# A PEER decoder step: seven gather slots in place of eight, and query weights in two transfers per head

**Profiler page.** How to read it: one execution, slowest core, us unless ns; L and a number is a source line. 1 busy time by engine, 2 the same in 40 slices (tenths; PEclk the granted TensorE clock), 3 DMA queues, 4 the chain that set the end, 5 groups by cost and what they waited for, 6 DMA issues and landing times.

```text
span 1650.3 us, 21351 instructions
## 1 busy us (share of the span) xinstructions
PE 1230.2 (75%) x6384; PEld 569.4 (34%) x6384; DVE 1211.0 (73%) x2911; ACT 692.3 (42%) x1991; POOL 861.6 (52%) x1127
## 2 busy tenths in 40 slices
PE   7998887766776776776976757676767677768665
PEld 6876655321233343322422313232323232323110
DVE  3768866888878777677788786767677767767776
ACT  3222125644444444343454653434344443434444
POOL 0355204755656656465577555655555555555552
PEclk9999999877788888777988787777777776777666
DMA  7321579999999999999999999999999999999996
GB/s 217 118 91 58 131 226 374 388 418 419 417 418 396 408 415 417 417 418 413 355 420 419 416 420 416 420 413 420 416 419 412 412 409 405 409 413 415 417 419 272
DMA packets 109171, 605.52 MB, mean 367 GB/s; under 512 B 22632, under 2 KB 25192, under 8 KB 42496
## 3 DMA queue, kind: packets, MB, share of 16 engines
q0 software_dynamic: 74880, 545.29, 80.6%
q1 hardware_dynamic: 34160, 58.86, 10.9%
q10 hardware_dynamic: 16, 0.02, 0.0%
HBM read 600.94 MB, written 3.19 MB: 366 GB/s over the span
## 4 chain that ended last, share of the span: by engine, by line
DMA 45%; PE 22%; DVE 14%; POOL 6%; ACT 5%; issue 4%; DVEq 3%; SPq 1%; POOLq 0%
DMA arena<-in_uv,arena 44%; PE ps L1002 8%; DVE arena L1938 7%; PE ps L615 4%; POOL arena L2181 4%; DVEq L1385 3%; DVE arena L1388 3%; PE ps L953 3%; PE ps L687 3%; POOL arena L2180 2%; PE ps L972 2%; DVE arena L1394 1%; ACT arena L1315 1%; PE ps L666 1%; ACT arena L1311 1%
## 5 line engine op out<-in xcount | busy, mean ns | idle before, releaser
L1002 PE MATMUL ps<-arena 128*64 128x512 f32 x2048 | 693.2, 786 | 302.6 <-ACT arena L1315 301.6
L1938 DVE CUSTOM_DVE_ANT_0 arena<-arena 128x1024 f32<-128x1024 f32 x520 | 639.2, 1231 | 303.6 <-DMA arena<-in_uv,arena 286.3
L2181 POOL DMA_INDIRECT arena<-in_uv,arena x520 | 588.5, 1132 | 87.0 <-POOL arena L2180 19.3
L2180 POOL TENSOR_TENSOR arena<-arena 1x1 f32<-1x1 f32 x520 | 201.0, 387 | 546.8 <-PE ps L1002 463.3
L1309 ACT ACTIVATE arena<-arena 128x1 f32<-128x1 f32 x520 | 105.2, 202 | 710.6 <-DVE arena L1938 708.6
L1002 PEld LDWEIGHTS ps<-arena 128*64 128x64 f32 x2048 | 132.5, 163 | 736.9 <-ACT arena L1315 645.4
L1315 ACT ACTIVATE arena<-arena 128x64 f32<-128x64 f32 (+1 forms) x520 | 181.5, 349 | 17.0
L1311 ACT ACTIVATE arena<-arena 128x1 f32<-128x1 f32 x520 | 153.2, 295 | 16.9
L953 PEld LDWEIGHTS ps<-arena 128*128 128x128 f32 x1024 | 131.5, 211 | 38.3 <-issue 37.2
L615 PE MATMUL ps<-arena 128*128 128x264 f32 (+1 forms) x608 | 142.2, 388 | 2.8 <-ACT arena L1086 1.7
L953 PE MATMUL ps<-arena 128*128 128x128 f32 x1024 | 137.6, 298 | 1.8 <-DVE arena L1467 1.8
(11 more groups left out here) (155 smaller groups left out, 821.8 us busy)
## 6 DMA issues: line engine op xcount, KB each, us to landing
arena<-in_win SPq DMA_DIRECT2D x38, 512.0 KB, 3.6
arena<-in_wqk SPq DMA_DIRECT2D x60, 256.0 KB, 7.9
arena<-in_wout SPq DMA_DIRECT2D x24, 512.0 KB, 5.7
arena<-in_uv,arena POOLq DMA_INDIRECT x520, 15.0
arena<-in_xp SPq DMA_DIRECT2D x4, 512.0 KB, 6.5
out_yp<-arena SPq DMA_DIRECT2D x4, 512.0 KB
arena<-in_wqk SPq DMA_DIRECT2D x15, 128.0 KB, 8.2
arena<-in_const SPq DMA_DIRECT2D x1, 832.0 KB, 7.5
```

What stands on the lines that cost most here:

```text
L1002: last = mm(ps[64 * c:64 * c + 64, b + s % 2, :], diag[:, s % 8, :], ring[:, SLOT_OF[k], D + 512 * c:D + 512 * c + 512], start=(s < 2 and ...
L1938: v.tensor_tensor_reduce(out=here, in0=here, in1=row, scale=1.0, scalar=0.0, op0=MUL, op1=ADD, accum_out=hsel[:, u % 2, s:s + 1]).then_inc ...
L2180: pool.tensor_tensor(carrier[:, 1:2], carrier[:, 0:1], carrier[:, 0:1], ALU.add).then_inc(S["carried"], 1)
L2181: pool.indirect_dma_start(out=ring[:, SLOT_OF[k], :], out_offset=None, in_=a["uv"][:, :], in_offset=bass.IndirectOffsetOnAxis(ap=idx[:, t, ...
```

**Timings so far.**

| what | us |
|---|---|
| median of three runs | 1650.69 (1650.07 to 1650.92) |
| the profiled execution's own time | 1652.13 |
| span of the profiled execution | 1650.3 |
| VectorE busy | 1211.0 (73%) |
| TensorE matmul busy | 1230.2 (75%) |
| DMA share of the chain that ended last | 45% |

**Computes.**

```python
h = x + W_out(concat[A, B, C, D](rmsnorm(x) @ W_in));  x = h + peer_ffn(rmsnorm(h))

def peer_ffn(x, wq, k1, k2, u_tab, v_tab):
    q = jnp.matmul(xt, wq).reshape(n, PEER_HEADS, 2, PEER_QDIM // 2)
    s1 = jnp.einsum('nhc,hkc->nhk', q[:, :, 0], k1)
    s2 = jnp.einsum('nhc,hkc->nhk', q[:, :, 1], k2)
    ...                                   # top 16 of each, top 16 of the 256 sums: e, g
    hsel = jnp.einsum('tsd,td->ts', u_tab[eb], xb)
    wgt = gb * jax.nn.gelu(hsel, approximate=False)
    return jnp.einsum('ts,tsd->td', wgt, v_tab[eb])
```

**Patch.** The ring rows that the gathers go round become seven; row 7 of the ring is used by none, and its space stays reserved. The 2048 query columns of a head are loaded by two transfers of 1024 columns (512 KB each) in place of four of 512, and the second waits for the count of `slot_used` that the third waited for.

```diff
 RING = 8
-SLOT_OF = [0, 1, 2, 3, 4, 0, 1, 2, 3] + [(5, 6, 7, 4, 0, 1, 2, 3)[k % 8] for k in range(8 * 65)]
-FREE = (0, 1, 2, 3, 4, 9, 10, 11)
+SLOT_OF = [0, 1, 2, 3, 4, 0, 1, 2, 3] + [(5, 6, 4, 0, 1, 2, 3)[k % 7] for k in range(8 * 65)]
+FREE = (0, 1, 2, 3, 4, 9, 10)
...
-                if 0 <= k < 4:
-                    sp_.dma_start(wqk[:, 512 * k:512 * k + 512], a["wqk"][0][:, 512 * k:512 * k + 512]).then_inc(d_wqk, 16)
+                if 0 <= k < 2:
+                    sp_.dma_start(wqk[:, 1024 * k:1024 * k + 1024], a["wqk"][0][:, 1024 * k:1024 * k + 1024]).then_inc(d_wqk, 16)
...
-                for k in range(4):
+                for k in range(2):
                     if u >= LEAD:
-                        sp_.wait_ge(S["slot_used"], TOPK * (u - LEAD) + 2 + 2 * k)
-                    sp_.dma_start(wqk[:, 512 * k:512 * k + 512], a["wqk"][QLOADS[n]][:, 512 * k:512 * k + 512]).then_inc(d_wqk, 16)
+                        sp_.wait_ge(S["slot_used"], TOPK * (u - LEAD) + 2 + 4 * k)
+                    sp_.dma_start(wqk[:, 1024 * k:1024 * k + 1024], a["wqk"][QLOADS[n]][:, 1024 * k:1024 * k + 1024]).then_inc(d_wqk, 16)
...
-                    pe.wait_ge(d_wqk, 64 * (n + 1))
+                    pe.wait_ge(d_wqk, 32 * (n + 1))
```

**Effect.** Change in run time: +0.61%.

| kernel | median us | range | ratio to the kernel before (95%) |
|---|---|---|---|
| before | 1650.69 | 1647.88 to 1652.09 | |
| after | 1659.07 | 1657.49 to 1664.04 | 1.0061 (1.0041 to 1.0081) |

The change makes the kernel slower by 8.4 us (five runs of each kernel). The order of the instructions on TensorE, VectorE, ScalarE and GpSimd is the same in both kernels; only the ring row that a gather uses, and the transfers of the query weights, differ. So what is to be found is waiting, not work.

What follows compares the result with a forecast made beforehand. It took the DMA engines as the bound from about 250 us to the end. It summed 1650.7 + 8.5 for the ring row - 4 for the weights to about 1655 us, range 1648 to 1663.

Steps and rivals of the forecast that it cites:

- the ring row: Using seven rows instead of eight lets the DMA queue run dry in weak stretches, adding some +8.5 us.
- the weights: Loading query columns in 4 KB pieces gives back about half of 0.5 us a head, some 4 us over 15 loads.
- The bound: From about 250 us to the end DMA engines limit the kernel; any microsecond with nothing queued is added to the end.
- One row is 2.5 us of queue: A gathered row of 1.05 MB takes about 2.5 us, so one row less takes that from the queue.
- No cost where the queue is long: Where some 9 us are queued nothing is lost; 1000 to 1040 us should stay at a full DMA share.
- A cost where TensorE frees rows late: Where mixers hold TensorE and the queue is short, each gap of the supply grows by up to 2.5 us.
- the first slices: The first profile slices of the gathers, at 374 and 388 GB/s, were to lose about 4 us.
- other weak places: Weak places outside the first gather slices and 780 to 870 us were to lose 1 us.
- the dip: Slices at 413 to 416 GB/s between ones at about 420, put down to 2 KB weight pieces, some 0.5 us a head.
- the wait for the weights has slack: Waiting for the query weights has slack of several slots and stays off the path.
- strongest case for the other side: Queue dry only from 780 to 810 us: row costs 2 us, larger transfers give 6, ending at 1646.5; faster had chance 0.16.
- floor of a gather that finds the queue empty: Time from issue to landing for a gather with nothing queued ahead, estimated at 6 us.

**Why the prediction was right in direction and range, and which of its terms missed.**

The prediction was 1655 us (1648 to 1663), slower, from +8.5 us for the ring row and -4 us for the weights. The kernel took 1659.07 us, 8.4 us over before (0.61%). The main cause is the ring row: with seven rows alone, and the weights as before, the kernel took 1663.3 us beside 1652.13, so 11.2 us more (0.57 to 0.83%).

- **The bound.** The prediction had the DMA engines as the bound from 250 us on, and each microsecond in which they have nothing queued as added to the end. The traces fit that. Full stretches stayed full (416 GB/s before and 418 after, from 1000 to 1040 us), and the time went to stretches that thinned out, such as 550 to 560 us, 415 GB/s before and 302 after.
- **One row is 2.5 us of queue.** Right: the median time of a gather from issue to landing fell from 15.0 to 12.4 us.
- **No cost where the queue is long.** Right within the noise: with eight rows up to gather 248 and seven from there the kernel took 1652.24 us, a ratio of 1.0004 (0.9994 to 1.0015).
- **A cost where TensorE frees rows late.** Right in mechanism. In one such place TensorE waits some 5 us for a ScalarE step of the mixer in both kernels, and the pause between the issues of two gathers grows from 5.6 to 9.4 us. Their landings lie 4.5 us apart instead of 2.5, so 2.0 us are lost there, and the prediction had put such a loss at up to 2.5 us. That TensorE's late release opens the gaps is read from the trace (GpSimd idle for 7.38 us until a matmul of line 1002 had ended); that it is the missing row which costs the time is shown by the runs. With seven rows alone the same kind of gap stood at 528 us, where the wait was 6.5 us and the pause grew from 6.7 to 10.4 us. No run took TensorE's wait away.
- **The size of that cost: the term that was mis-sized.** It was put at 4 us for the first slices, 3 to 4 us for 780 to 870 us, and "1 us in other weak places". In the trace with seven rows alone the lag behind the kernel before grew by 2.2 us up to 326 us, by 4.1 us from there to 580 us, and by 2.4 us from 759 to 928 us. That the three add up to 8.7 us, close to the 8.5 predicted, is luck: the first was put too high, the last a little too high, and the weak places between them too low. Those were put at 1 us, and their slices before moved 396 to 419 GB/s. A full share did not say how much was left: from 380 to 390 us it was 1.02 before and 0.89 after, and from 540 to 560 us 1.00 to 1.01 before and 0.91 to 0.82 after. By the medians the ring row cost 11.2 us, 2 us more than this one trace shows; where those are lost stays open.
- **The weights.** Put at -4 us; with the two transfers alone the kernel took 1649.66 us, a ratio of 0.9983 (0.9974 to 0.9992), so -2.5 us. The interval, 1.3 to 4.3 us, still holds the 4 us, so the direction was right and the size is not shown to be wrong. About half of the dip did come back in the trace of that kernel: the lower slices from the 23rd to the 29th moved 416, 416, 413 and 416 GB/s before, and 417, 418, 417 and 419 with the two transfers, beside 420. The prediction also said that the wait for the weights has slack and stays off the path; nothing got slower, which fits.

The ring row was priced 2.7 us too low and the saving on the weights 1.5 us too high, together about the 4 us between 1655 and 1659.07. Only the first of these is clear of the noise: the interval of the ring row is 9.4 to 13.7 us, above the 8.5. The prediction's strongest case for the other side, 1646.5 us (its terms add up to 1646.7), needed a ring row that costs 2 us and transfers that save 6; they were 11.2 and 2.5.

The floor of a gather that finds the queue empty was estimated at 6 us. The shortest time from issue to landing was 5.9 us in the kernel before and 5.5 us in the one after. The Trainium skill, on its page "DMA: Bandwidth & Descriptors", section "Bandwidth", has a 1 MB transfer issued from GpSimd at 6.15 us of busy DMA time, and 16 MB at 425 GB/s. The first does not hold for the gathers here, where 1 MB took 5.5 us from issue to landing at the least, and the measurement decides. The second agrees with the about 418 GB/s of this case's full stretches.

**What to carry to other kernels.**

Where a ring of buffers feeds a kernel that is bound by DMA, look at its depth stretch by stretch. Here a row was worth nothing that could be measured where the queue was long, and its cost was made where the consumer pauses. So read the time from issue to landing stretch by stretch, take the floor of a lone transfer off, and compare what is left with one transfer's time. A DMA share of 1.00 did not show that margin here. And the price of depth was steep rather than even: the eighth row was worth 11.2 us and the seventh 34.5 us, nearly all of it made before 930 us, where the mixers' matmuls (lines 666 to 687, the last at 844.5 us) sit between the consumer's steps. No run moved these matmuls, so their part is read from the traces.

**What the runs showed of the hardware that was not expected.**

- Larger transfers at the same total size gave something though gathers held nine tenths of the traffic: 30 transfers of 512 KB in place of 60 of 256 KB, with rows of 4 KB per partition in place of 2 KB, made the kernel 2.5 us faster (0.08 to 0.26%). From 930 to 1600 us two packets of 2 KB took 171.0 ns before, and one of 4 KB took 161.7 ns.
- The first dot came 2.4 and 2.7 us later in two kernels (eight rows, then seven; six rows) in which nothing is changed ahead of it, and in both the 32 matmuls of the first query took 5.30 us, in place of 3.81 us at a granted clock of 1.00. A difference of that size at the front of two single traces is not to be put down to a change.
